# Down projection: hi and lo parts of two items in one instruction, and twelve raw slots

**Profiler page.** The page is one execution under the profiler, slowest core; times in us unless marked ns, Lnnn a source line. Parts: engine busy times, 40 slices in busy tenths (PEclk is TensorE's granted clock), DMA queues, the critical chain, the costliest instruction groups (busy, mean ns, idle before and its releaser), DMA issues.

```text
span 703.5 us, 9442 instructions
## 1 busy us (share of the span) xinstructions
PE 689.3 (98%) x3380; PEld 577.5 (82%) x3380; DVE 433.1 (62%) x739; ACT 336.1 (48%) x624; POOL 140.2 (20%) x129
## 2 busy tenths in 40 slices
PE   8999999999999999999999999999999999999985
PEld 6987888888888888888998888888888888888863
DVE  5669997767876236647923433333334337988997
ACT  6678787467766344433222222222222225677741
POOL 2110000000001000000245565355533415100000
PEclk9999999999999999999999999999999999999998
DMA  8221112211113522351357666654466433676643
GB/s 322 76 91 61 61 67 84 90 60 61 61 61 133 225 90 91 115 214 61 105 186 247 210 223 224 209 195 157 163 230 209 150 110 99 187 218 209 186 129 135
DMA packets 34723, 102.09 MB, mean 145 GB/s; under 512 B 3584, under 2 KB 3712, under 8 KB 34688
## 3 DMA queue, kind: packets, MB, share of 16 engines
q1 hardware_dynamic: 27504, 74.36, 31.1%
q0 software_dynamic: 7184, 27.27, 11.6%
HBM read 87.99 MB, written 13.63 MB: 144 GB/s over the span
## 4 chain that ended last, share of the span: by engine, by line
PE 77%; DVE 10%; DMA 6%; ACT 4%; issue 2%; POOL 0%; SPq 0%; DVEq 0%; ACTq 0%
PE ps L1375 23%; PE ps L1377 23%; PE ps L1376 23%; DVE sl L855 4%; DMA raw<-tw 3%; DMA raw<-in_wdn 2%; PE ps L1457 2%; DVE al L855 2%; PE ps L1443 2%; PE ps L1413 1%; ACT rope L590 1%; PE ps L1408 1%; ACT sh L824 1%; DMA x_raw<-in_xT 1%; PE ps L1418 1%
## 5 line engine op out<-in xcount | busy, mean ns | idle before, releaser
L855 DVE TENSOR_TENSOR sl<-raw,sh 128x512 fp32r<-128x512 f32 (+1 forms) x113 | 113.6, 1006 | 76.6 <-ACT sh L805 76.6
L1375 PE MATMUL ps<-hTh,sh 128*128 128x512 f32 x320 | 124.5, 389 | 0.0
L1376 PE MATMUL ps<-hTh,sl 128*128 128x512 f32 x320 | 124.5, 389 | 0.0
L1377 PE MATMUL ps<-hTl,sh 128*128 128x512 f32 x320 | 124.5, 389 | 0.0
L805 ACT ACTIVATE sh<-raw 128x1024 fp32r<-128x1024 f32 x36 | 38.2, 1062 | 146.5 <-PE ps L1377 137.3
L847 DVE TENSOR_TENSOR sl<-raw,sh 128x1024 fp32r<-128x1024 f32 x50 | 61.8, 1235 | 54.5 <-ACT sh L574 54.3
L1375 PE MATMUL ps<-xh,sh 128*128 128x512 f32 x224 | 90.4, 404 | 1.0 <-DVE xl L1181 0.8
L1377 PE MATMUL ps<-xl,sh 128*128 128x512 f32 x224 | 87.6, 391 | 0.0
L1376 PE MATMUL ps<-xh,sl 128*128 128x512 f32 x224 | 87.3, 390 | 0.0
L574 ACT ACTIVATE sh<-raw 128x1024 fp32r<-128x1024 f32 x50 | 52.9, 1059 | 43.0 <-PE ps L1377 36.4
L1376 PEld LDWEIGHTS ps<-hTh,sl 128*128 128x128 f32 x320 | 60.1, 188 | 12.5
(11 more groups left out here) (211 smaller groups left out, 1268.2 us busy)
## 6 DMA issues: line engine op xcount, KB each, us to landing
raw<-in_slabs SPq DMA_DIRECT2D x86, 512.0 KB, 3.3
stage<-in_wdn POOLq DMA_DIRECT2D x11, 1024.0 KB, 9.0
tw<-tsum POOLq DMA_DIRECT2D x11, 1024.0 KB, 5.7
raw<-tw SPq DMA_DIRECT2D x44, 256.0 KB, 2.8
raw<-in_wdn SPq DMA_DIRECT2D x33, 256.0 KB, 2.8
x_raw<-in_xT SPq DMA_DIRECT2D x8, 256.0 KB, 5.1
res<-in_x POOLq DMA_DIRECT2D x1, 2048.0 KB, 9.7
late_raw<-in_slabs SPq DMA_DIRECT2D x4, 512.0 KB, 4.3
```

The costliest lines, as they stand in the source:

```text
L855: return dve.tensor_tensor(dst, src, hi.bitcast(F32), ALU.subtract)
L1375: pe.matmul(dst, lh, rh, start=start, stop=False)
L1376: pe.matmul(dst, ll, rh, start=False, stop=False)
L1377: return pe.matmul(dst, lh, rl, start=False, stop=stop)
```

**Starting point.**

- median of 3 runs: 705.5 us (705.21 to 706.83)
- profiled execution, its own time: 705.27 us
- span in the profile: 703.5 us
- PE busy (TensorE matmul): 689.3 us, 98%
- DVE busy (VectorE): 433.1 us, 62%
- ACT busy (ScalarE): 336.1 us, 48%
- POOL busy (GpSimd): 140.2 us, 20%
- mean DMA rate: 145 GB/s

**Task.**

```python
def swiglu_ffn(x, w_gate, w_up, w_down):
    h = jax.nn.silu(jnp.einsum('bsd,df->bsf', x, w_gate)) * jnp.einsum('bsd,df->bsf', x, w_up)
    return jnp.einsum('bsf,fd->bsd', h, w_down)

h = layer_norm(DEEPNORM_ALPHA * h + ff, ln2_g[l], ln2_b[l])
```

**Patch.** Items are split and subtracted two at a time, 0 and 1, 2 and 3, and so on; the 77th stands alone. Where two neighbours belong to one product, one instruction parts both left operands (128x512 in two pieces); where they belong to two products, there is one instruction for each. The right operands of a pair are always parted by one instruction (128x1024). Eight new raw slots (`dn_raw`) lie over `hTh`, the hidden state's hi part, which is free when the last feed-forward slab is done. The first eight items still go through the old four slots; from the ninth on all twelve are used.

```diff
-DN_RAW = 4
+DN_RAW = 12
...
+        dn_raw = at("dn_raw", 32, [P, 8 * 512])
...
+        def raw_slot(e):
+            return 8 + e % 4 if e < 8 else (e - 8) % DN_RAW
...
+        def item_raw(e, count=1):
+            r = raw_slot(e)
+            if r >= 8:
+                return raw[:, (r - 8) * 512:(r - 8 + count) * 512]
+            return dn_raw[:, r * 512:(r + count) * 512]
...
+        def one_product(e):
+            return e // PAIRS == (e + 1) // PAIRS
...
-                if e < DN_RAW:
+                if e < 4:
                     sp.wait_ge(lo_ready, ready(N_DN - 2) + e // 2)
-                else:
+                elif e < 8:
+                    sp.wait_ge(item_ready, e - 3)
+                elif e == 8:
+                    sp.wait_ge(slab_done, N_DN)
+                elif e >= 8 + DN_RAW:
                     sp.wait_ge(item_ready, e - DN_RAW + 1)
-                sp.dma_start(item_raw(e), (tw if summed else wdn)[i, w]).then_inc(item_landed[e % DN_RAW], 16)
+                elif e >= 16:
+                    sp.wait_ge(item_ready, e - 11)
+                sp.dma_start(item_raw(e), (tw if summed else wdn)[i, w]).then_inc(item_landed[raw_slot(e)], 16)
...
             def item_split(e):
...
+                s = e % RING
+                if e + 1 < ITEMS and one_product(e):
+                    part_free(e, e + 2)
+                    act.activation(ah[:, s:s + 2, :], item_parts(e), ACT.Copy)
                 else:
-                    act.wait_ge(item_done, e - RING + 1)
-                act.activation(ah[:, e % RING, :], item_part(e), ACT.Copy)
-                act.wait_ge(item_landed[e % DN_RAW], 16 * (e // DN_RAW + 1))
-                act.activation(item_slot(sh, e), item_raw(e), ACT.Copy).then_inc(item_hi, 1)
+                    part_free(e, e + 1)
+                    act.activation(ah[:, s, :], item_part(e), ACT.Copy)
+                    if e + 1 < ITEMS:
+                        part_free(e + 1, e + 2)
+                        act.activation(ah[:, s + 1, :], item_part(e + 1), ACT.Copy)
+                count = min(2, ITEMS - e)
+                for m in range(e, e + count):
+                    act.wait_ge(item_landed[raw_slot(m)], 16 * raw_uses(m))
+                act.activation(item_slot(sh, e, count), item_raw(e, count), ACT.Copy).then_inc(item_hi, count)
...
             def item_low(e):
-                dve.wait_ge(item_hi, e + 1)
-                low(al[:, e % RING, :], item_part(e), ah[:, e % RING, :])
-                low(item_slot(sl, e), item_raw(e), item_slot(sh, e)).then_inc(item_ready, 1)
+                s = e % RING
+                count = min(2, ITEMS - e)
+                dve.wait_ge(item_hi, e + count)
+                if count == 2 and one_product(e):
+                    low(al[:, s:s + 2, :], item_parts(e), ah[:, s:s + 2, :])
+                else:
+                    for m in range(e, e + count):
+                        low(al[:, m % RING, :], item_part(m), ah[:, m % RING, :])
+                low(item_slot(sl, e, count), item_raw(e, count), item_slot(sh, e, count)).then_inc(item_ready, count)
...
             for e in range(RING, ITEMS):
-                item_low(e)
+                if e % 2 == 0:
+                    item_low(e)
```

More of the change, by code:

```diff
@@ L399, in item_part, with raw_uses, item_slot, item_parts @@
             return parts[:, i, PRODUCTS[p][0] * 2 * P:(PRODUCTS[p][0] + 1) * 2 * P]
[L401 to L405, removed]
+        def raw_slot(e):
+            return 8 + e % 4 if e < 8 else (e - 8) % DN_RAW
+        def raw_uses(e):
+            if e < 8:
+                return e // 4 + 1
+            return (e - 8) // DN_RAW + (3 if raw_slot(e) >= 8 else 1)
+        def item_raw(e, count=1):
[3 more added lines that the diff above has]
+            return dn_raw[:, r * 512:(r + count) * 512]
+        def item_slot(ring, e, count=1):
+            return ring[:, item_offset(e):item_offset(e) + 512 * count]
+        def item_parts(e):
+            p, i = divmod(e, PAIRS)
+            return parts[:, i:i + 2, PRODUCTS[p][0] * 2 * P:(PRODUCTS[p][0] + 1) * 2 * P]
+        def one_product(e):
+            return e // PAIRS == (e + 1) // PAIRS
         block = ctx.enter_context(nc.Block())
@@ L805, in _, with part_free @@
                     act.activation(slot(sh, m), raw_of(m), ACT.Copy).then_inc(hi_ready, 1)
-            def item_split(e):
[L809 to L819, removed]
-                else:
-                    act.wait_ge(item_done, e - RING + 1)
-                act.activation(ah[:, e % RING, :], item_part(e), ACT.Copy)
-                act.wait_ge(item_landed[e % DN_RAW], 16 * (e // DN_RAW + 1))
-                act.activation(item_slot(sh, e), item_raw(e), ACT.Copy).then_inc(item_hi, 1)
+            def part_free(e, end):
+                for e in range(e, end):
+                    p, i = divmod(e, PAIRS)
+                    if e == 0:
+                        act.wait_ge(t_stored, 16 * PAIRS)
+                    if p == M5:
+                        act.wait_ge(part_made, 3 * i + 1)
+                    if e == M1 * PAIRS:
+                        act.wait_ge(part_made, 3 * PAIRS)
+                    if p == M3:
+                        act.wait_ge(s3_made, i + 1)
+                    if e < RING:
+                        act.wait_ge(slab_done, N_DN - SPL + 1 + e // 2)
+                    else:
+                        act.wait_ge(item_done, e - RING + 1)
@@ L831, in _ @@
                 item_split(2 * r)
-                item_split(2 * r + 1)
             for e in range(RING, ITEMS):
-                item_split(e)
+                if e % 2 == 0:
+                    item_split(e)
                 for k in (TB, TB + 1):
@@ L1331, in _ @@
                 item_low(2 * r)
-                item_low(2 * r + 1)
             for e in range(RING, ITEMS):
-                item_low(e)
+                if e % 2 == 0:
+                    item_low(e)
                 if e <= M7 * PAIRS + RING - 2 and e % PAIRS == RING - 2 and e > PAIRS:
```

**Outcome.** New time over old: 1.0022, so close to no change.

The changed kernel takes 707.4 us (median of 11 runs, 706.49 to 708.48) beside 705.51 us for the kernel before (median of 11 runs, 705.07 to 706.83 but for one of 863.24, which the ratio leaves out): a ratio of 1.0022, 95% interval 1.0014 to 1.0030. It is slower by 1.5 us by the ratio and by 1.9 us by the medians. The profiled execution took 706.75 us; its span is 705.0 us, 1.5 us more than before, so the two traces show a difference of that size.

A forecast was written before the change was run, and what follows sets the result against it. TensorE was taken to set the pace before the last normalisation, VectorE to limit the tail's two TensorE waits. The later pair start against savings from pairs and last load summed to -0.6 to +0.3 us: 705.4 us, range 704.2 to 706.8.

The forecast's parts named there:

- TensorE bounds the items before the tail: Feed-forward slabs to last normalisation: TensorE sets the pace, about 1.31 us an item, so extra slots buy nothing before the tail.
- The 1.31 us an item: TensorE's time for an item of six matmuls, from 55 matmuls in 12.00 us of one stretch of full work.
- Twelve slots help only the last load: Tail: a last load issued long before gives back about 0.7 us; ScalarE otherwise waits for the ring, not raw slots.
- A pair saves 0.16 us of VectorE: VectorE's low parts: a pair of 512 and 1024 columns should cost about 1.72 us for 1.88.
- TensorE's gap at the first item of the last product: TensorE's 2.06 us wait until VectorE has taken the bank was to grow by some 0.7 us.
- two terms: At the gap: VectorE starts about 1.3 us later on its crowded stretch; four pairs to the bank give back 0.6 us.
- What comes behind the gap is given back, most of it: Behind the gap: four more pairs and the early last load give back 0.6 and about 0.7 us, most of it hidden.
- The strongest way to slower: Beside GpSimd's sums: low parts of 0.88 and 1.14 us double, a pair takes 4.0 us, the time is 707.0 us.

**Why the prediction was wrong.**

The main cause is the pairing of the last two products' items, M7 and M4. There VectorE, not TensorE, sets the pace, and a pair makes it wait for two items where it waited for one. With items 54 to 76 parted one at a time, and all else of the change kept, the kernel took 704.53 us. Timed together, the kernel before took 705.48 us, the twelve raw slots for loads without any pairs 704.54, and the changed kernel 706.80. So the slots gain 0.9 us, and the pairs cost 2.3 us on top.

- *TensorE bounds the items before the tail, so nothing counts there.* Right. With pairs up to item 53 and with no pairs at all, both with twelve slots, the times were 704.53 and 704.54 us, and in every trace TensorE takes 89.53 or 89.54 us from the first item to the end of M7. (The 1.31 us an item that the prediction read from a window are 1.36: the matmuls start 0.227 us apart. Its sum does not hang on that.)
- *Twelve slots help only the last load, some 0.7 us.* Right in mechanism, a little larger: with the slots alone 704.54 us, 0.9 less than before. VectorE's wait of 0.75 us before item 76 was gone.
- *A pair saves 0.16 us of VectorE.* Nearly: a pair took 1.69 to 1.74 us in the tail where two items took 1.83 to 1.88.
- *TensorE's gap at the first item of the last product, M4, which waits until VectorE has taken the banks of M7 (added its sums to the residual), grows by some 0.7 us.* This is the step that failed: it grew from 2.06 to 4.27 us, by 2.2. The sum had two terms, and both were sized well: VectorE's crowded stretch began 1.40 us later (1.3 forecast), and four pairs saved 0.48 us (0.6). Two terms were missing. Ahead of items 64 and 65 ScalarE has the square root of a normalisation step in its queue, and their splitting started behind it (668.20 us, the root 668.00). The variance that it needs came behind the low parts of item 62, and VectorE had those of item 63 to do while ScalarE took the root; with pairs the variance comes behind both items, nothing of that size is left to do, and VectorE waited for the hi parts of items 64 and 65: with the hand-over it lost 0.97 us. And two normalisation steps, each fed by the step just before, used to have an item's subtraction between them and their source; now they stood next to it and added 0.4 us. 1.40 - 0.48 + 0.97 + 0.4 is the 2.3 us by which M7's banks were taken later (0.07 of it because all of the items run that much later in this execution). With the square root moved behind items 64 and 65 the idle time vanished, the banks were 1.24 us late, the gap shrank to 3.30 us and the kernel took 706.04 us.
- *What comes behind the gap is given back, most of it.* True as far as it went: up to its last low part VectorE gave back 1.27 us (0.6 and 0.7 forecast), so that this part came 1.03 us later and not 0.6 earlier, by the failed step alone; and TensorE no longer waited for the last items, worth 1.95 us. But the larger gap brought the clock down, which the forecast did not have: six matmuls behind it took 2.70 us for 1.46. Most of that cost lies hidden behind VectorE, as far as the runs show. With unused matmuls put into the gap the clock stayed up, TensorE waited for low parts instead, and the kernel still took 706.68 us. In one execution where the clock stayed low for twelve matmuls the time was 707.4 us; the median of that timing was 706.8.
- *The strongest way to slower, low parts doubling beside GpSimd's sums, to 707.0 us.* The time came out near it by another road, which is chance. Pairs there took 2.8 us, not 4.0, and TensorE did not wait.

The gap itself was not the loss either. With M7's banks taken ahead of the low parts of items 68 and 69, it shrank to 1.82 us, three new waits appeared behind it, and the kernel took 706.74 us. The stretch from M7's last matmul to M4's last one was 19.37 us before; it was 20.77 us both there and with the unused matmuls, at the full clock. So VectorE's finishing times for the low parts of M4 set the end.

What stays open: of the 2.3 us by which the banks came later, only the wait at the square root was timed (some 0.8 to 1.4 us of the median, by which timing of the changed kernel it is set against); the later start of a pair and the two normalisation steps are read from the trace. What the clock costs is bounded, not measured: the variants were not timed beside the changed kernel, and by their ratios to the kernel before (1.0007 with the unused matmuls, 1.0021 with the change as it is) keeping the clock up could be worth up to 1 us. By the traces the stretch above is 0.11 us shorter with the clock kept up than where it was low for six matmuls, and 1.18 us shorter than where it was low for twelve.

**What to carry to other kernels.**

Joining two producer instructions saves their fixed cost (here 0.12 us of VectorE a pair) where the producer is short of time, but it also joins two waits: look first at whether the stage is bound by throughput or by how soon the first of the two is ready. Before joining work on an in-order engine, list the small operations that sit between the joined ones, and who waits for them; here a variance sat between two of VectorE's items, and when it came later a square root of 0.29 us held 1.5 us of ScalarE's splitting behind it. Where a change has two parts, time them apart: here the slots alone were the faster kernel.

**What the runs showed of the hardware.**

Beside GpSimd's additions, from 590 us to 601 us before and to 605 us after, every subtraction of VectorE took the same extra time, whatever its size; behind them it took the usual time again. By the timelines 256 columns took 0.95 us instead of 0.42, 512 took 1.23 instead of 0.68, 1024 took 1.75 instead of 1.21: about 0.54 us for each instruction. Half as many instructions thus lost half as much, so the doubling that was feared did not come. GpSimd paid as well: its eleven sums took 14.67 us for 10.94 before. The Trainium skill, in "SBUF — State Buffer", section "Who interferes with whom", says that a VectorE instruction with two SBUF inputs contends with a GpSimd instruction that reads SBUF, and that the port pair which the two share is an exclusive lock. A cost per instruction that does not grow with size fits that, and the 0.54 us are this case's.

TensorE's clock fell to the lower of its levels (matmuls 0.43 us apart for 0.227; granted clock 0.86 over the 12 us from 680 us) right behind gaps of 3.30 and 4.27 us in all three profiles that have such a gap, for 6, 12 and 14 matmuls. Behind gaps of 1.8 to 2.1 us it stayed full in three profiles, and in one it fell, five matmuls later, for eight matmuls. The Trainium skill, in "TensorE: Matmul & The Clock Gate", Part 1, gives the clock two states, 1.2 and 2.4 GHz, and says that the number of matmuls at the lower one, at a kernel's start, varies from run to run. The two spacings here agree, and the lengths behind these gaps vary likewise.
